# Norm statistics of an eight-core decoder trunk: squares added in fours before the product with ones

### What is the reference?

```python
def rms_norm(x, g):
    xf = x.astype(jnp.float32)
    y = xf * lax.rsqrt(jnp.mean(xf * xf, axis=-1, keepdims=True) + EPS)
    return (y * g.astype(jnp.float32)).astype(x.dtype)

for i in range(DEPTH):                       # 2 layers
    h = modulate(rms_norm(x, norm_g[i, 0]), shift[:, 0], scale[:, 0])
    x = x + 0.5 * gate[:, 0, None, :] * swiglu_ffn(h, ffn_w_in[i, 0], ffn_w_out[i, 0])
    h = modulate(rms_norm(x, norm_g[i, 1]), shift[:, 1], scale[:, 1])
    y = gmlp_mixer(...) if i == 0 else conv_mixer(...)
    x = x + gate[:, 1, None, :] * y
    h = modulate(rms_norm(x, norm_g[i, 2]), shift[:, 2], scale[:, 2])
    x = x + 0.5 * gate[:, 2, None, :] * swiglu_ffn(h, ffn_w_in[i, 1], ffn_w_out[i, 1])
return rms_norm(x, final_g)                  # D_MODEL = 2048, so 7 norms in all
```

### What does the change do?

The first tile of the first norm keeps one product with ones for each square. In the other 20 tiles VectorE adds four squares by two additions in bf16 (704 columns, then 352), and one product with ones takes the sum. The additions are put into the order at the next square, ahead of it, and the product four units later. There are 8 buffers for squares where there were 3, and a flush of everything held back first puts in the additions of a last group of four.

```diff
     def flush_pe(self, keep=0):
-        while len(self.deferred) > keep:
-            self.emit(*self.deferred.pop(0))
+        if keep == 0:
+            self.quad_sum()
+        while self.deferred and (keep == 0 or self.deferred[0][0] <= self.nsq - 2 * keep):
+            self.emit(*self.deferred.pop(0)[1])
...
     def stat(self, kc, ti):
+        if self.nsq < KC:
...
+            return
+        self.quad_sum()
         n = self.nsq
         self.nsq += 1
         self.emit("square", n, kc, ti, self.x_at.get((kc, ti)))
-        self.deferred.append(("stat", n, kc, ti, self.nst))
+        if kc % 4 == 3:
+            self.quad = ("stat", n // 4, kc // 4, self.nst)
+
+    def quad_sum(self):
+        if self.quad is not None:
+            self.emit("quad", self.nquad)
+            self.nquad += 1
+            self.deferred.append((self.nsq, self.quad))
+            self.quad = None
...
                 elif kind == "stat":
-                    n, kc, ti, tiles_before = a
-                    if kc == 0 and tiles_before:
+                    n, q, tiles_before = a
+                    if q == 0 and tiles_before:
                         e.wait_ge(S["root"], tiles_before)
-                    e.wait_ge(S["sq"], n + 1)
-                    e.matmul(stb[:, 0:TN], lhsT=onesD, rhs=sq[n % 3], start=(kc == 0),
-                             stop=(kc == KC - 1)).then_inc(S["sq_gone"], 1)
+                    e.wait_ge(S["quad"], n - 3)
+                    e.matmul(stb[:, 0:TN], lhsT=onesD, rhs=sq[4 * (n % 2)], start=(q == 0),
+                             stop=(q == 3)).then_inc(S["sq_gone"], 1)
...
-                    if n > 2:
-                        e.wait_ge(S["sq_gone"], n - 2)
-                    e.activation(out=sq[n % 3], in_=xs[:, kc, ts_[ti]], func=AF.Square).then_inc(S["sq"], 1)
+                    if n > 7:
+                        e.wait_ge(S["sq_gone"], n // 4 - 1)
+                    e.activation(out=sq[n % 8], in_=xs[:, kc, ts_[ti]], func=AF.Square).then_inc(S["sq"], 1)
...
+                elif kind == "quad":
+                    n, = a
+                    e.wait_ge(S["sq"], 4 * n + 4)
+                    lo, hi = sq2[n % 2]
+                    e.tensor_tensor(out=lo, in0=lo, in1=hi, op=ALU.add).then_inc(S["quad_lo"], 1)
+                    e.wait_ge(S["quad_lo"], n - 3)
+                    e.tensor_tensor(out=sq[4 * (n % 2)], in0=sq[4 * (n % 2)], in1=sq[4 * (n % 2) + 1],
+                                    op=ALU.add).then_inc(S["quad"], 1)
```

More of the change, by code:

```diff
@@ L167, in __init__ @@
         self.kz = self.kz1 = self.ky = self.kt = self.kq = 0
-        self.nsq = 0
+        self.nsq = self.nquad = 0
+        self.quad = None
         self.tf_gone = [None] * 3
@@ L404, in stat @@
     def stat(self, kc, ti):
+        if self.nsq < KC:
+            n = self.nsq
+            self.nsq += 1
+            self.emit("square", n, kc, ti, self.x_at.get((kc, ti)))
+            self.deferred.append((self.nsq, ("stat_first", n)))
+            self.nquad = self.nsq // 4
+            return
+        self.quad_sum()
         n = self.nsq
@@ L407, in stat @@
         self.emit("square", n, kc, ti, self.x_at.get((kc, ti)))
-        self.deferred.append(("stat", n, kc, ti, self.nst))
+        if kc % 4 == 3:
[5 more added lines that the diff above has]
+            self.deferred.append((self.nsq, self.quad))
+            self.quad = None
     def root(self, ti):
-        self.emit("root", ti, self.nsq, self.nst + 1)
+        self.emit("root", ti, self.nquad, self.nst + 1)
         self.nst += 1
@@ L1144, in build_program @@
     LN0 = AB0 + 16 * T + (NS - NSF) * PIECE
-    assert LN0 + 352 <= cur[0]
+    SQ0 = LN0 + 352
+    assert SQ0 + 8 * TN <= cur[0]
+    sq = [carve(TN, at=SQ0 + i * TN) for i in range(8)]
+    sq2 = [[carve(2 * TN, at=SQ0 + (4 * i + 2 * j) * TN) for j in range(2)] for i in range(2)]
     sums = [[carve(half, at=SUM0 + (3 * p + i) * half).rearrange("p (c t) -> p c t", c=8) for i in range(3)] for p in range(2)]
@@ L1159, in build_program @@
     nbuf = [carve(TN * 2, F32) for _ in range(2)]
-    sq = [carve(TN) for _ in range(3)]
     maskb = carve(128)
@@ L1262, in build_program @@
               "ada_used", "ada_hi", "ada_lo", "mod",
-              "sq", "sq_gone",
+              "sq", "quad_lo", "quad", "sq_gone",
               "root", "rstd",
@@ L1377, in tensor @@
                     ins.then_inc(full(y)[0], 1)
-                elif kind == "stat":
-                    n, kc, ti, tiles_before = a
+                elif kind == "stat_first":
+                    n, = a
                     if n == 0:
                         e.wait_ge(S["const"], 1)
-                    if kc == 0 and tiles_before:
+                    e.wait_ge(S["sq"], n + 1)
+                    ins = e.matmul(stb[:, 0:TN], lhsT=onesD, rhs=sq[n % 8], start=(n == 0), stop=(n == KC - 1))
+                    if n % 4 == 3:
+                        ins.then_inc(S["sq_gone"], 1)
+                elif kind == "stat":
+                    n, q, tiles_before = a
+                    if q == 0 and tiles_before:
                         e.wait_ge(S["root"], tiles_before)
-                    e.wait_ge(S["sq"], n + 1)
-                    e.matmul(stb[:, 0:TN], lhsT=onesD, rhs=sq[n % 3], start=(kc == 0),
-                             stop=(kc == KC - 1)).then_inc(S["sq_gone"], 1)
+                    e.wait_ge(S["quad"], n - 3)
+                    e.matmul(stb[:, 0:TN], lhsT=onesD, rhs=sq[4 * (n % 2)], start=(q == 0),
+                             stop=(q == 3)).then_inc(S["sq_gone"], 1)
                 elif kind == "ada_out":
```

### What did one profiled run look like?

One profiled execution on the slowest core, in us unless ns is written; L12 is line 12 of the kernel. 1 busy time (PEld: TensorE's weight loads), 2 busy tenths in 40 slices (PEclk: granted clock), 3 DMA queues, 4 the chain that ended last, 5 costly groups with the idle time before them and its releaser, 6 DMA issues.

```text
span 4818.8 us, 100969 instructions; the slowest of 8 cores (4798.8 to 4818.8 us)
## 1 busy us (share of the span) xinstructions
PE 4435.0 (92%) x34404; PEld 3288.6 (68%) x34404; DVE 3026.4 (63%) x5482; ACT 1059.3 (22%) x2285; POOL 1170.9 (24%) x1354
## 2 busy tenths in 40 slices
PE   0499999998999999999999999999897699999998
PEld 0266877774455777887767877776675467877775
DVE  7447777774455677778747877785425334555556
ACT  1410111115314211111141111113435431110112
POOL 0100321224003312322242222224643231211220
PEclk9899999999999999999999999999998899999999
DMA  9688888886385678888749888885758635444443
GB/s 292 153 177 169 174 178 178 184 172 138 63 200 124 136 172 182 184 175 180 172 95 191 181 179 178 179 179 120 151 96 145 132 65 86 80 80 80 80 81 107
DMA packets 438224, 709.30 MB, mean 147 GB/s; under 512 B 86752, under 2 KB 128608, under 8 KB 437344
## 3 DMA queue, kind: packets, MB, share of 16 engines
q0 software_dynamic: 171424, 335.66, 43.6%
q1 hardware_dynamic: 266304, 367.18, 26.7%
HBM read 1006.66 MB, written 31.72 MB: 215 GB/s over the span
## 4 chain that ended last, share of the span: by engine, by line
PE 83%; DMA 5%; DVE 4%; issue 3%; ACT 2%; SPq 2%; POOL 1%; DVEq 0%; ACTq 0%; POOLq 0%
PE bank L1309 39%; PE bank L1375 27%; PE bank L1326 12%; PE bank L1471 2%; DVE SB L1647 2%; PE bank L1413 2%; DMA SB<-wstream 1%; PE bank L1445 1%; DMA SB<-xT 1%; PE bank L1385 1%; POOL SB L1927 1%; SPq L2049 1%; DMA SB<-adaw 1%; ACT SB L1501 1%; DMA SB<-gws 1%
## 5 line engine op out<-in xcount | busy, mean ns | idle before, releaser
L1309 PE MATMUL bank<-SB 128*128 128x264 bf16 x16912 | 1915.2, 276 | 9.8 <-DVE SB L1739 6.2
L1309 PEld LDWEIGHTS bank<-SB 128*128 128x128 bf16 x16912 | 1653.7, 98 | 261.3 <-issue 10.9
L1375 PE MATMUL bank<-SB 128*128 128x352 bf16 x9216 | 1425.3, 314 | 29.6 <-DMA SB<-wstream 12.6
L1375 PEld LDWEIGHTS bank<-SB 128*128 128x128 bf16 x9216 | 899.2, 98 | 509.1 <-issue 38.1
L1781 DVE SCALAR_TENSOR_TENSOR SB<-bank,SB 128x352 f32<-128x352 f32 x1248 | 723.0, 582 | 409.8 <-PE bank L1375 398.6
L1647 DVE SCALAR_TENSOR_TENSOR SB<-SB 128x512 f32<-128x512 f32 x1080 | 846.1, 783 | 46.4 <-DMA SB<-adaw 28.2
L1326 PE MATMUL bank<-SB 128*128 128x352 bf16 x4704 | 728.8, 317 | 28.4 <-ACT SB L1501 11.5
L1326 PEld LDWEIGHTS bank<-SB 128*128 128x128 bf16 x4704 | 463.8, 99 | 277.9 <-issue 30.6
L1918 POOL DMA_DIRECT2D SB<-wstream x324 | 252.8, 781 | 1620.0 <-PE bank L1375 1019.4
L1940 POOL TENSOR_TENSOR SB<-SB 128x264 bf16<-128x264 f32 x302 | 296.3, 981 | 1326.1 <-ACT SB L1533 1326.1
L1739 DVE TENSOR_TENSOR SB<-SB 128x1024 bf16<-128x1024 bf16 x604 | 407.5, 694 | 60.1 <-PE bank L1309 56.3
(11 more groups left out here) (94 smaller groups left out, 2156.0 us busy)
## 6 DMA issues: line engine op xcount, KB each, us to landing
SB<-wstream POOLq DMA_DIRECT2D x295, 1024.0 KB, 10.7
SB<-adaw SPq DMA_DIRECT2D x1152, 256.0 KB, 5.1
SB<-wstream POOLq DMA_DIRECT2D x32, 768.0 KB, 9.2
xspill<-SB SPq DMA_DIRECT2D x20, 704.0 KB, 5.2
SB<-xspill SPq DMA_DIRECT2D x20, 704.0 KB, 8.0
SB<-xT SPq DMA_DIRECT2D x3, 2816.0 KB, 26.0
outT<-SB SPq DMA_DIRECT2D x12, 704.0 KB, 3.3
SB<-hphase SPq DMA_DIRECT2D x48, 88.0 KB, 3.2
```

Of the source, the lines that this page charges most:

```text
L1309: ins = e.matmul(bank[z[0]][:, 0:TQ], lhsT=weights[:, kc, :], rhs=moving[:, kc, :], start=(opens and kc == 0), stop=(kc == 7), skip_group_ ...
L1375: ins = e.matmul(bank[y[0]][:, 0:TN], lhsT=pc[:, j * 512 + dcl * 128:j * 512 + dcl * 128 + 128], rhs=AB[:, chunks[j], ts_[ti]], start=(j = ...
```

### What were the times without the change?

| what | value |
|---|---|
| runs of the kernel before | 4816.65, 4828.01 and 5423.78 us |
| the profiled execution's own time | 4820.34 us |
| its span on the slowest core | 4818.8 us |
| spans of the eight cores | 4798.8 to 4818.8 us |
| mean granted TensorE clock | 0.968 to 0.980 |
| TensorE busy (matmuls) | 4435.0 us, 92% |
| VectorE busy | 3026.4 us, 63% |
| ScalarE busy | 1059.3 us, 22% |
| GpSimd busy | 1170.9 us, 24% |
| TensorE's share of the chain that ended last | 83% |

### What happened to the run time?

Change in run time: +0.48%.

The changed kernel is slower. Its median is 4852.23 us; the ratio of its times to those of the kernel before is 1.0048, with a 95% interval from 1.0035 to 1.0062, about 23 us.

What follows compares the result with a forecast made beforehand. TensorE was taken to set the pace in each sub-block's last output product. Terms of -36, -18 and +17 us gave -37 us; about two thirds, 25 us, off about 4823 us gave 4799 us, range 4778 to 4826 us.

Steps and rivals of the forecast that it cites:

- The products' price: Last output product of each sub-block: a product with ones costs TensorE about 0.15 us; removing 240 saves 36 us.
- a third off its sum: Some stages end at a transfer that doesn't come sooner, so about two thirds of -37 us count: 25 us.
- The cost at tile ends: At flushes before another tile's output, TensorE waits for update, both additions and hand-overs: 11 places, about 1.5 us each, 17 us.
- The forecast gain of 18 us from shorter waits for squares: Products with ones, now four units later, mostly stop waiting for squares: most of 18.5 us from 1650 to 4600 us ends.
- Mostly in VectorE's idle time: 80 pairs of additions on VectorE, estimated at 0.48 and 0.25 us, together 58 us busy, fall mostly in its idle time.
- The forecast's strongest case against itself: VectorE's modulation work stands ahead of additions at those flushes and in the opening part; waits become 5 us each: 4842 us.

### Why was the prediction wrong?

The forecast was 25 us faster than the kernel before; the changed kernel is 23 us slower (ratio 1.0048, interval 1.0035 to 1.0062).

**The main cause.** Where a tile ends, everything held back is put into the order at once, and the product with ones of the last four squares now stands directly behind two additions on VectorE. TensorE waited 46.7 us at the ends of 18 tiles, where it had waited 5.1 us. With the last four squares of each tile in single products again (which also takes away 20 of the 80 pairs of additions), these waits were 3.8 us and the kernel was level with the kernel before (1.0002, interval 0.9989 to 1.0015) instead of 23 us slower.

**The products' price was right.** Eight output matmuls at 0.15 us and 1.35 us from unit to unit gave 0.15 us for a product and 36 us for 240. With the additions left out the kernel was 39 us faster than before (ratio 0.992, interval 0.989 to 0.9951). The forecast took a third off its sum for stages that end at a transfer. No such loss shows in the 39 us, but the interval, 24 to 53 us, doesn't rule it out.

**The cost at tile ends was mis-sized: 17 us forecast, 42 us measured.** The forecast counted 11 tile ends in front of another tile's output, at 1.5 us. There are 12 outside the first norm, and they took 28.4 us in all; the plain ones measured 1.72 us. In the busier places VectorE had more in front of the additions: one in the last output of FFN 3 took 5.1 us as a mean of the cores. And the forecast left out the tiles that end in front of another sub-block, or of the kernel's end, taking VectorE to be ahead there. It was not: these six ends took 18.3 us together, 10.35 us of it at the convolution's entry, where the building of the taps stands ahead of the additions in VectorE's order.

**The forecast gain of 18 us from shorter waits for squares did not come.** The waits of products with ones inside a tile fell by 11 us, but waits for a bank that the update of x frees rose by 23 us, so 12 us more were waited where 18 us less was forecast: of all the terms, this one was off by most. Most of the exchange has nothing to do with the additions: with them left out, the waits of all three kinds (at tile ends, inside tiles, for banks) were 31.9 us against 31.0 us before. I read it so, that the product's wait for its square was where TensorE met the pace of the engines behind it, and that with this wait gone it met the same pace at the bank that it needs next. One more run fits: with all 336 products back behind their own squares, and the additions made besides, waits for a bank were 5.6 us again and those for squares inside a tile 37.6 us.

**"Mostly in VectorE's idle time" was the third step that failed.** VectorE has 37% idle time, but in one order with the updates that TensorE depends on. With the additions made besides and read by nobody, and all 336 products as before, the kernel was 15 us slower (ratio 1.0031, interval 1.0021 to 1.0041). They also took 100 us and not 58 us: 53.4 us for the 80 first ones and 47.1 us for the 80 second ones (VectorE's busy time rose by less, 87 us, as neighbouring instructions overlap). At the durations that they have apart from GpSimd's work, 518 and 343 ns, they would take 69 us, an estimate; the other 31 us came beside it.

**The sum with what was measured.** Over the whole span, as a mean of the cores, TensorE was busy for 4432.0 us before and for 4395.0 us without additions: 37 us for the 240 products. In the changed kernel the same matmuls as without additions took 4410.1 us, 15 us more. TensorE's idle time rose from 376.0 us before to 420.3 us in the changed kernel, 44 us: 42 us at tile ends and 12 us for squares and banks, which is 53 us before rounding, less 9 us of other waits, for transfers among them. -37 + 15 + 44 = 22 us, as against 23 us from the ratio; VectorE's last instructions, too, start 22 us later as a mean of the cores. From the forecast's sum of -37 us to the measured 23 us it is 60 us: 25 us at tile ends, 30 us in waits for squares and banks, 15 us of slower matmuls, less those 9 us and 1 us more from the products.

The forecast's strongest case against itself was that VectorE's work on the modulation vectors stands ahead of the additions where a tile ends, that each such wait becomes 5 us, and that the time is 4842 us. It had the place right, and such a step of 0.74 us did stand just ahead at the tile end in the last output of FFN 1 that the timeline shows. But the 12 ends took 2.4 us each and not 5 us, and waits for banks and slower matmuls were not in it, so that its time came out near the measured one was in good part luck. What the forecast misjudged was that a wait with no work between maker and user was priced at its bare length, when VectorE's queue decides it.

**The 15 us of slower matmuls** go with TensorE's clock. In the changed kernel TensorE was busy for 125.9 us while the granted clock was at its lower level, 1.2 GHz, and without additions for 95.0 us, as means of the cores; at the upper level these 31 us more would have been half as long, which gives an estimate of 15 us. Three stretches of the last output of FFN 2, core 0 of the changed kernel; the granted clock stands behind the engines, ahead of the DMA share:

```profile
2455.00:2465.00 10.00, 8.04 (x53) 4.83 (x51) 8.44 (x11) 6.22 (x12) 7.64 (x8) 1.00 0.10 35
2465.00:2475.00 10.00, 7.27 (x25) 3.65 (x26) 5.62 (x9) 5.85 (x11) 3.28 (x3) 0.52 0.17 54
2475.00:2485.00 10.00, 10.00 (x67) 6.48 (x66) 7.35 (x12) 6.76 (x13) 7.64 (x9) 0.97 0.64 107
```

And TensorE's waits there:

```profile
2463.54 0.31 PE L1412 MATMUL bank<-SB 128*128 128x352 bf16 x1 [0.81 <-DVE SB L1706]
...
2465.48 2.51 PE L1396 MATMUL bank<-SB 128*128 128x352 bf16 x8 [1.63 <-DVE SB L1816]
...
2470.24 0.45 PE L1412 MATMUL bank<-SB 128*128 128x352 bf16 x1 [2.25 <-DVE SB L1706]
```

TensorE had waited 0.81 and 1.63 us, for an addition and for an update, just ahead of 2465.5. Then the granted clock was 0.52 for 10 us, which is the level of 1.2 GHz, and eight output matmuls took 2.51 us instead of 1.36 us; after one more wait of 2.25 us it came back to 0.97. In the kernel without additions the granted clock of this last output (2380 to 2510 us on core 0) is 1.00. The kernel before has one such stay in it too, and the changed kernel two (0.96 and 0.94 over 2380 to 2520 us). This is read from the traces; no run was made for it alone. The Trainium skill, page "TensorE: Matmul & The Clock Gate", part 1, ties the two levels to how busy the array has been; these rows agree with that.

### What carries over to other kernels?

Work taken off the engine that sets the pace is worth what it measures there (here 39 us), but what replaces it is priced by where its result is needed: look for the places where an order is flushed, and count there the whole queue of the engine that makes the operand. Idle time of an in-order engine is not free if what it delivers to the pace-setting engine stands in the same queue (here 15 us for additions that nobody reads). And before a wait is booked as a gain, ask which wait ends it next; here, with the additions left out, 31.0 us of waits before were 31.9 us after, under another name.

### What did the runs show of the hardware?

The two additions on VectorE, bf16 with both inputs in SBUF, took far longer beside GpSimd. In the eight cores' traces of the changed kernel, those that overlap no tensor operation of GpSimd take 518 ns (704 columns) and 343 ns (352 columns). On core 0, 28 of the 80 of either size do overlap one, and their means are 929 and 1027 ns. The longest come to 2.3 us, for 352 columns (timeline of core 0 of the changed kernel):

```profile
1130.26 0.97 DVE L1704 TENSOR_TENSOR SB<-SB 128x704 bf16<-128x704 bf16 x1 [1.39 <-ACT SB L1515]
...
1131.33 2.31 DVE L1706 TENSOR_TENSOR SB<-SB 128x352 bf16<-128x352 bf16 x1
1131.62 1.81 POOL L1962 TENSOR_TENSOR SB<-SB 128x352 f32<-128x352 f32 x2
1133.56 1.06 DVE L1816 SCALAR_TENSOR_TENSOR SB<-bank,SB 128x352 f32<-128x352 f32 x2
...
1133.79 0.31 PE L1412 MATMUL bank<-SB 128*128 128x352 bf16 x1 [2.03 <-DVE SB L1706]
```

The addition lasts until GpSimd's two multiplications are over, and update and product wait behind it. It had started 0.29 us ahead of them, and they took 1.81 us together, no more than twice the 0.93 us that one takes while VectorE is idle: it was VectorE that lost the time, though it had started first. VectorE's operations that take one input from a bank don't show it: the update of x has a mean of 582 ns apart from GpSimd's work and 571 ns beside it, and a 264-column addition with one input in a bank 428 ns both ways. Its operations with both inputs in SBUF do: on core 0 the 512-column step on the modulation vectors takes 746 ns apart and 880 ns beside, the taps' 1152-column addition 751 and 1097 ns. This is read from overlaps and is not an experiment: no run took GpSimd's work away, and how much of the 15 us of the additions by themselves is due to it stays open. In the Trainium skill, the page "SBUF — State Buffer", section "Who interferes with whom", says that a VectorE instruction with two SBUF inputs contends with a GpSimd instruction that reads SBUF, since its second input comes through an interface that the two share, and that one with at most one SBUF input does not. The trace agrees on both.
